# A two-layer hybrid block on one core: the delta net's 128 x 128 inverses built as two 64 x 64 diagonal blocks, and weight splits of the odd layer moved ahead

## What was changed

Blocks of 64 without transposes, and earlier splits.

In the rounds, X, its transpose, `lt`, `ct` and U hold only the two 64 x 64 diagonal blocks of each head: block b lies in partitions 64b to 64b + 63, four heads side by side, so a tile is 128 x 256. A product of four heads is eight products of 64 x 64 x 64, on the two diagonal quarters of the PE array in turn, into one bank. There are five rounds, s = 2 to 32. Each has C X (8 products), X + (X's part) as 16 products into one bank, where the identity times X adds the old X, and the product for XT (8). U carries the minus sign. Before the rounds, X is made once by eight products with the identity. The last level (s = 64) is the coupling of the two blocks: 4 products, ACT's copy, 4 products, and XT of 128 x 128 is put together by two ACT copies, one DVE memset and one DVE copy. The product with beta becomes three DVE operations that write the blocks apart. In the odd layer, four calls for splits are put ahead of the pointwise stretches on DVE and ahead of `q_high` on ACT.

PE, in `dn_pe`:

```diff
+    def dn_halves(self, d):
+        x, t = self.dn_flat(d, "X"), self.dn_flat(d, "XT")
+        return x[:, 0:256], x[:, 256:512], t[:, 0:256], t[self.half(d), 256:512]
...
+        def halves(use, f):
+            ap = self.psum(pe, use)
+            for h in range(4):
+                for b in range(2):
+                    last = f(self.half(b), slice(h * 64, h * 64 + 64), ap[self.half(b), h * 64:h * 64 + 64])
+            last.then_inc(*done("psum_full", use))
...
-            for s in self.LEVELS:
...
-                four(("dn_x", i, s), lambda h, o: pe.tr(o, w["XT"][:, h, :], ident))
-                yield
+            halves(("dn_x", i, 2), lambda r, c, o: pe.mm(o, XT[r, c], ident[r, r]))
+            yield
+            for s in self.LEVELS[:-1]:
...
-                four(("dn_u", i, s), lambda h, o: pe.mm(o, ct[:, h * P:(h + 1) * P], w["X"][:, h, :]))
+                halves(("dn_u", i, s), lambda r, c, o: pe.mm(o, ct[r, c], X[r, c]))
                 yield
...
-                four(("dn_y", i, s), lambda h, o: pe.mm(o, w["U"][:, h, :], w["XT"][:, h, :]))
+                def next_x(r, c, o):
+                    pe.mm(o, ident[r, r], X[r, c], True, False)
+                    return pe.mm(o, XT[r, c], U[r, c], False, True)
+                halves(("dn_x", i, 2 * s), next_x)
+                halves(("dn_y", i, s), lambda r, c, o: pe.mm(o, U[r, c], XT[r, c]))
                 yield
...
+                last = pe.mm(ap[two, c], off[:, c], X[one, c])
...
+                last = pe.mm(ap[one, c], U[two, c], XT[two, c])
```

DVE, in `dn_dve`:

```diff
-            v.tt(fl(w["lt"]), self.bank(("dn_bb", i)), fl(w["lt"]), ALU.mult).then_inc(*done("dve_drain", ("dn_bb", i)))
+            beta = h4(("dn_bb", i))
+            for r in (one, two):
+                v.tt(c4(lt)[r, :, :], beta[r, :, r], w["lt"][r, :, r], ALU.mult)
+            v.tt(c4(off), beta[one, :, two], w["lt"][one, :, two], ALU.mult).then_inc(*done("dve_drain", ("dn_bb", i)))
...
-                v.tt(fl(w["XT"]), fl(w["XT"]), self.bank(("dn_y", i, s)), ALU.subtract).then_inc(*done("dve_drain", ("dn_y", i, s)))
+                v.tt(XT, XT, self.bank(("dn_y", i, s))[:, 0:256], ALU.add).then_inc(*done("dve_drain", ("dn_y", i, s)))
...
+            v.memset(w["XT"][two, :, one], 0.0).then_inc(*done("dn_xt_zero", i))
...
+            v.copy(w["XT"][one, :, two], c4(self.bank(use)[one, 0:256])).then_inc(*done("dve_drain", use))
```

ACT, in `dn_act`:

```diff
-                a.act(fl(w["U"]), self.bank(use), ACT.Copy).then_inc(*done("act_drain", use))
+                a.act(U[r, 0:256], self.bank(use)[r, 0:256], ACT.Copy, scale=-1.0).then_inc(*done("act_drain", use))
+                if s == 64:
+                    a.wait_ge(*on("dve_drain", ("dn_y", i, 32)))
+                    for r in (one, two):
+                        a.act(w["XT"][r, :, r], XT[r, :].rearrange("p (h j) -> p h j", h=4), ACT.Copy)
+                    a.last.then_inc(*done("dn_xt_diagonal", i))
```

The odd layer, DVE (`odd_dve`, the same in the loop over `between`) and ACT (`odd_act`):

```diff
             for f in during:
+                self.lo_upto(v, "%s%d" % f)
                 next(work)
                 fill(*f)
...
             fill(*during[0])
+            self.hi_upto(a, "%s%d" % during[1])
             q_high(half, order, 0)
...
+            self.hi_upto(a, "%s%d" % between[0])
             q_high(half, order, 1)
```

More of the change, by code:

```diff
@@ L85 @@
           "dn_consts": [("dnsum", 8 * 8), ("dnmean", 4 * 4), ("tri0", P), ("tri1", P), ("after0", P), ("after1", P),
-                        *[(f"lev{d}_{s}", P) for d in range(2) for s in (1, 2, 4, 8, 16, 32, 64)]]}
+                        ("ident64", 64), *[(f"lev{d}_{s}", 64) for d in range(2) for s in (1, 2, 4, 8, 16, 32)]]}
 CAT = {}
@@ L143, in shape_constants @@
     c["after0"], c["after1"] = 1 - c["tri0"], 1 - c["tri1"]
[L144 to L149, removed]
+    j = np.arange(64)
+    c["ident64"] = (i[:, None] % 64 == j[None, :]).astype(float)
+    for s in (1, 2, 4, 8, 16, 32):
+        same = (i[:, None] % 64 // (2 * s)) == (j[None, :] // (2 * s))
+        first, first_j = (i // s) % 2 == 0, (j // s) % 2 == 0
+        c[f"lev0_{s}"] = (same & first[:, None] & ~first_j[None, :]).astype(float)
+        c[f"lev1_{s}"] = (same & ~first[:, None] & first_j[None, :]).astype(float)
     return {g: np.ascontiguousarray(np.concatenate([c[n] for n, _ in names], 1).astype(np.float32))
@@ L2429, with half, dn_flat @@
     LEVELS = (2, 4, 8, 16, 32, 64)
+    @staticmethod
+    def half(b):
+        return slice(64 * b, 64 * b + 64)
+    def dn_flat(self, d, name):
+        return self.x[:, 4 * d + ("lt", "X", "XT", "U").index(name), :]
+    def dn_halves(self, d):
+        x, t = self.dn_flat(d, "X"), self.dn_flat(d, "XT")
+        return x[:, 0:256], x[:, 256:512], t[:, 0:256], t[self.half(d), 256:512]
     def dn_pe(self, pe):
@@ L2440, in four @@
             last.then_inc(*done("psum_full", use))
+        def halves(use, f):
[4 more added lines that the diff above has]
+            last.then_inc(*done("psum_full", use))
         def steps(d, t, n):
             w, i = self.dn_w[d], (d, n)
+            X, XT, _, off = self.dn_halves(d)
+            U, one, two = self.dn_flat(d, "U"), self.half(d), self.half(1 - d)
             kt = self.dn_kc[:, :, t * P:(t + 1) * P] if t < 2 else self.dn_k[:, :, (t - 2) * P:(t - 1) * P]
@@ L2461, in steps @@
             yield
-            for s in self.LEVELS:
-                pe.wait_ge(*(on("dn_xt1", i) if s == 2 else on("dve_drain", ("dn_y", i, s // 2))))
-                four(("dn_x", i, s), lambda h, o: pe.tr(o, w["XT"][:, h, :], ident))
-                yield
+            pe.wait_ge(*on("dn_xt1", i))
+            halves(("dn_x", i, 2), lambda r, c, o: pe.mm(o, XT[r, c], ident[r, r]))
+            yield
+            for s in self.LEVELS[:-1]:
                 ct = self.tmp.at(("dn_ct", i, s))
@@ L2468, in steps @@
                 pe.wait_ge(*on("dn_ct", i, s))
-                four(("dn_u", i, s), lambda h, o: pe.mm(o, ct[:, h * P:(h + 1) * P], w["X"][:, h, :]))
+                halves(("dn_u", i, s), lambda r, c, o: pe.mm(o, ct[r, c], X[r, c]))
                 yield
                 pe.wait_ge(*on("act_drain", ("dn_u", i, s)))
-                four(("dn_y", i, s), lambda h, o: pe.mm(o, w["U"][:, h, :], w["XT"][:, h, :]))
-                yield
+                if s > 2:
+                    pe.wait_ge(*on("dve_drain", ("dn_y", i, s // 2)))
+                def next_x(r, c, o):
[3 more added lines that the diff above has]
+                halves(("dn_y", i, s), lambda r, c, o: pe.mm(o, U[r, c], XT[r, c]))
+                yield
+            pe.wait_ge(*on("act_drain", ("dn_x", i, 64)))
+            ap = self.psum(pe, ("dn_u", i, 64))
+            for h in range(4):
+                c = slice(h * 64, h * 64 + 64)
+                last = pe.mm(ap[two, c], off[:, c], X[one, c])
+            last.then_inc(*done("psum_full", ("dn_u", i, 64)))
+            yield
+            pe.wait_ge(*on("act_drain", ("dn_u", i, 64)))
+            pe.wait_ge(*on("dve_drain", ("dn_y", i, 32)))
+            ap = self.psum(pe, ("dn_y", i, 64))
+            for h in range(4):
+                c = slice(h * 64, h * 64 + 64)
+                last = pe.mm(ap[one, c], U[two, c], XT[two, c])
+            last.then_inc(*done("psum_full", ("dn_y", i, 64)))
+            yield
+            pe.wait_ge(*on("dn_xt_diagonal", i))
+            pe.wait_ge(*on("dn_xt_zero", i))
             pe.wait_ge(*on("dve_drain", ("dn_y", i, 64)))
@@ L2526, in dn_dve @@
         fl = lambda ap: ap.rearrange("p h j -> p (h j)")
-        m4 = lambda n: self.const(n).unsqueeze(1).to_broadcast([P, 4, P])
+        m4 = lambda n: self.const(n).unsqueeze(1).to_broadcast([P, 4, 64])
+        c4 = lambda ap: ap.rearrange("p (h j) -> p h j", h=4)
         h4 = lambda use: self.bank(use).rearrange("p (h j) -> p h j", h=4)
@@ L2532, in steps @@
             qt = t >= 2
+            _, XT, lt, off = self.dn_halves(d)
+            one, two = self.half(d), self.half(1 - d)
             last, b0, c = (P - 1 if d == 0 else 0), 8 + d * 4, w["cols"]
@@ L2549, in steps @@
             v.wait_ge(*on("psum_full", ("dn_bb", i)))
-            v.tt(fl(w["lt"]), self.bank(("dn_bb", i)), fl(w["lt"]), ALU.mult).then_inc(*done("dve_drain", ("dn_bb", i)))
+            beta = h4(("dn_bb", i))
+            for r in (one, two):
+                v.tt(c4(lt)[r, :, :], beta[r, :, r], w["lt"][r, :, r], ALU.mult)
+            v.tt(c4(off), beta[one, :, two], w["lt"][one, :, two], ALU.mult).then_inc(*done("dve_drain", ("dn_bb", i)))
             yield
             v.wait_ge(*on("dve_drain", ("dn_bb", i)))
-            v.tt(w["XT"], w["lt"], m4(f"lev{d}_1"), ALU.mult)
+            v.tt(c4(XT), c4(lt), m4(f"lev{d}_1"), ALU.mult)
             v.settle()
-            v.tt(w["XT"], m4("ident"), w["XT"], ALU.subtract).then_inc(*done("dn_xt1", i))
-            for s in self.LEVELS:
+            v.tt(c4(XT), m4("ident64"), c4(XT), ALU.subtract).then_inc(*done("dn_xt1", i))
+            yield
+            for s in self.LEVELS[:-1]:
```

(26 more changed lines are left out.)

## What the kernel has to compute

```python
lmat = jnp.where(strict, jnp.einsum('bhncd,bhnsd->bhncs', kb, k) * decay, 0.0)
rhs = jnp.concatenate([vb, kb * jnp.exp(gc)[..., None]], axis=-1)
sol = lax.linalg.triangular_solve(lmat, rhs, left_side=True, lower=True, unit_diagonal=True)
```

## The kernel as it stood

| what | value |
|---|---|
| runs: median (lowest to highest) | 3534.81 us (3530.66 to 3535.01) |
| profiled execution, its own time | 3527.18 us |
| its span, first to last instruction | 3525.4 us |
| mean granted clock of TensorE | 0.951 |
| busy share of the span | PE 91%, DVE 54%, ACT 34%, POOL 6% |

### Its profile

How to read it: one execution, slowest core, us unless ns; L and a number is a source line. 1 busy time by engine, 2 the same in 40 slices (tenths; PEclk the granted TensorE clock), 3 DMA queues, 4 the chain that set the end, 5 groups by cost and what they waited for, 6 DMA issues and landing times.

```text
span 3525.4 us, 37156 instructions
## 1 busy us (share of the span) xinstructions
PE 3215.8 (91%) x15078; PEld 2522.1 (72%) x15078; DVE 1914.1 (54%) x2652; ACT 1195.4 (34%) x1779; POOL 218.6 (6%) x195
## 2 busy tenths in 40 slices
PE   7999998999999999998889999699889898988886
PEld 5787766678786688874468888576568886767674
DVE  5546566555553443445758564525454444367774
ACT  4323334332332222233532222435533332332332
POOL 1000100000010000010010000000002121100001
PEclk9999999999999899998999999899989998979998
DMA  3333222243332132330034443331110001223321
GB/s 116 125 110 115 91 90 78 80 129 108 110 101 93 60 107 81 100 104 30 1 106 169 174 171 114 103 96 37 62 30 1 1 1 42 84 102 102 107 91 72
DMA packets 87026, 307.87 MB, mean 87 GB/s; under 512 B 8744, under 2 KB 22568, under 8 KB 84553
## 3 DMA queue, kind: packets, MB, share of 16 engines
q1 hardware_dynamic: 86856, 305.50, 26.8%
HBM read 290.79 MB, written 14.68 MB: 87 GB/s over the span
## 4 chain that ended last, share of the span: by engine, by line
PE 55%; DVE 9%; ACT 4%; issue 2%; POOL 0%; DMA 0%; POOLq 0%; DVEq 0%; ACTq 0%
PE bank L322 53%; PE bank L325 2%; DVE x_tiles L331 1%; DVE w_lo L331 1%; DVE hy_U L331 1%; ACT h_hi L328 1%; DVE tmp L339 1%; DVE hy_T L331 1%; ACT w_hi L328 1%; DVE rms L345 0%; ACT L328 0%; DVE rstd L345 0%; DVE h_lo L339 0%; DVE h_lo L331 0%; DVE rstd L331 0%
## 5 line engine op out<-in xcount | busy, mean ns | idle before, releaser
L322 PE MATMUL bank<-h_lo,w_hi 128*128 128x512 f32 x2504 | 1037.1, 414 | 138.7 <-DVE w_lo L331 88.7
L322 PE MATMUL bank<-h_hi,w_hi 128*128 128x512 f32 x2504 | 1012.9, 405 | 0.0
L322 PE MATMUL bank<-h_hi,w_lo 128*128 128x512 f32 x2504 | 1012.0, 404 | 0.0
L322 PEld LDWEIGHTS bank<-h_lo,w_hi 128*128 128x128 f32 x2504 | 483.8, 193 | 330.2 <-issue 142.2
L331 DVE TENSOR_TENSOR w_lo<-w_raw,w_hi 128x1024 fp32r<-128x1024 f32 (+1 forms) x426 | 550.4, 1301 | 283.7 <-ACT w_hi L328 275.5
L322 PEld LDWEIGHTS bank<-h_hi,w_lo 128*128 128x128 f32 x2504 | 483.9, 193 | 119.5
L322 PEld LDWEIGHTS bank<-h_hi,w_hi 128*128 128x128 f32 x2504 | 484.9, 194 | 112.6 <-issue 3.4
L328 ACT ACTIVATE w_hi<-w_raw 128x1024 fp32r<-128x1024 f32 (+1 forms) x426 | 458.9, 1093 | 212.3 <-PE bank L322 143.5
L331 DVE TENSOR_TENSOR tmp<-bank,rstd 128x512 f32<-128x512 f32 x96 | 66.2, 690 | 314.7 <-PE bank L322 314.7
L328 ACT ACTIVATE x_tiles<-bank 128x512 f32<-128x512 f32 x204 | 121.6, 597 | 263.2 <-PE bank L322 134.5
L331 POOL TENSOR_TENSOR rms<-rms,square 128x512 f32<-128x512 f32 x63 | 81.3, 1290 | 1727.5 <-ACT square L328 1727.5
(11 more groups left out here) (374 smaller groups left out, 4295.1 us busy)
## 6 DMA issues: line engine op xcount, KB each, us to landing
w_raw<-in_ffn_gate SPq DMA_DIRECT2D x88, 512.0 KB, 4.3
w_raw<-in_ffn_up SPq DMA_DIRECT2D x88, 512.0 KB, 3.6
w_raw<-in_ffn_down SPq DMA_DIRECT2D x64, 704.0 KB, 4.2
w_raw<-in_dft_f SPq DMA_DIRECT2D x24, 512.0 KB, 3.6
w_raw<-in_e_mod SPq DMA_DIRECT2D x24, 512.0 KB, 3.7
w_raw<-in_o_mod SPq DMA_DIRECT2D x24, 512.0 KB, 3.7
w_raw<-in_e_na SPq DMA_DIRECT2D x20, 512.0 KB, 3.6
w_raw<-in_e_dn SPq DMA_DIRECT2D x20, 512.0 KB, 3.6
```

The lines of the kernel that those rows point to most:

```text
L322: return self.issue(lambda e: e.matmul(out, lhs, rhs, start=start, stop=stop, **kw))
```

## A guess before measuring

PE was busy nearly nine tenths, waiting for DVE's sums and masks in the delta net and low parts of weight splits in the odd passes. 3534.8 - 56 (28 each) = 3479 us, range 3449 to 3530.

## Measured

The edit saved 1.7% of the run time.

The changed kernel takes **3473.0 us** (median of 4 runs, 3472.3 to 3480.8), the kernel before 3534.6 beside it: a ratio of 0.983, with a 95% interval from 0.982 to 0.985. The forecast was 3479, with a range from 3449 to 3530.

The account below looks back on a forecast made before the run.

Parts of the forecast that it names:

- The slot: Delta net on PE: two half records of 64 x 64 x 64 side by side cost 0.058 us, bounds 0.04 to 0.116.
- the first rival: Delta net: the two halves, writing one bank, take turns, a slot costs 0.116 us, total 3603 us; chance 0.15.
- The rival of a slot in between: Delta net: about 0.08 us a slot, round 6.0, only the odd layer's gain remains, 3507 us; chance 0.12.
- the lower end of the range: Delta net with 0.04 us a slot: round 4.07, tile pair 22.4, -58 us; with the odd layer 3449.
- the preparation: Delta net ahead of the rounds: beta +0.4 us each direction, halved first level and subtraction, earlier first C X: together -0.5.
- The round: Delta net, both directions: from one C X to the next 5.07 us, 0.27 less than before, with DVE's mask late.
- The tile pair: Delta net: 27.9 us against 32.1 by the sum of its parts, -4.2 us a pair.
- The slow clock of the first round stays: Delta net, a tile's first round: its loss of 3.4 us (8.78 - 5.34) was left unchanged.
- the -28 of the forecast: Delta net's whole gain: -4.7 us for each of 6 tile pairs, -28 us.
- The odd passes: Odd layer: earlier splits shorten DVE's chain, low parts done at 39.4 us, PE's end at 44.1; -7.1 us a pass.
- -28 us for four: Odd layer's whole gain: -7.1 us in each of four passes, -28 us, bounds -20 to -36.
- The sum: Whole kernel: -28 and -28 give 3471 us profiled; with the median 7.6 us above that, 3534.8 - 56 = 3479.

Follow-up runs that it names:

- the filled one: Changed kernel with next level's mask ahead of DVE's sum, ACT's drains ahead of its high parts, and idle identity products on PE before tile pairs; 3437.6 us.
- half_by_half: Changed kernel, where each group of products issues all first halves and then all second halves, in place of half beside half; 3550.9 us.
- drain_first: Changed kernel, where ACT drains the odd passes' projections ahead of the transform's high parts instead of behind them; 3469.4 us.

## Looking back

### Why the prediction was right, point by point

**The slot.** I took 0.058 us from the ratio of columns, between 0.04 and 0.116. Two rows at a granted clock of 1.00 measure it, one half by itself in the changed kernel and both halves together in the filled one:

```profile
2657.03 0.68 PE L324 MATMUL bank<-x_tiles 64*64 64x64 f32 x8 [0.59 <-ACT x_tiles L330]
```

```profile
2872.37 0.68 PE L324 MATMUL bank<-consts,x_tiles 64*64 64x64 f32 x16 [0.70 <-DVE x_tiles L333]
```

Eight records of one half take 0.68 us, and sixteen of both halves the same 0.68. Take off the 0.22 us that one record lasts, and 0.46 is left for eight slots: 0.058. The halves write one bank here, which decides the first rival: they do not take turns. The sentence of the Trainium skill's page "TensorEngine Tiling (Array Packing)", Gotcha 1: PSUM Pressure, that different row tiles cannot access one bank at the same time, differs from these rows, and the measurement decides; these two halves lie in different columns, too, and so in different partitions of the bank. Halves in one bank and the same columns were not tried. `half_by_half` shows the condition that I did not name: half beside half in the order of issue.

The rival of a slot in between was wrongly added up. By the forecast's own sum, 0.08 us gives a round of 1.33 + 3.84 + 1.14 = 6.3 us, not 6.0, and a total near 3519, not 3507; the 3507 belongs to a slot of some 0.073. And the lower end of the range leaves out the 0.5 us a pair of the preparation. Neither moves the forecast.

**The round** was put at 5.07 and lasts 5.16. The order sum, mask, next C X was right, with PE waiting 0.94 us, not "over 1"; the second sum starts 0.32 us behind its products, where the earlier trace rows had 0.25, and that is most of the difference.

**The tile pair.** From the first X product to `dn_w` I had 27.9 + 3.4 = 31.3. The last pair of the changed kernel, against the earlier trace rows:

```profile
2895.07 1.97 PE L324 MATMUL bank<-consts,x_tiles 64*64 64x64 f32 x32 [4.70 <-DVE x_tiles L333]
2896.83 1.67 PE L324 MATMUL bank<-x_tiles,tmp 64*64 64x64 f32 x32
2902.38 1.15 PE L324 MATMUL bank<-x_tiles,tmp 64*64 64x64 f32 x32 [0.94 <-DVE tmp L333]
...
2924.70 1.49 PE L324 MATMUL bank<-x_tiles,dn_kb 128*128 128x128 f32 x11
```

29.63 us, and 30.0 on the mean of six. The step that was off is "The slow clock of the first round stays", with its loss left at 3.4: X takes 1.76 in place of 1.15, the first round 5.55 in place of 5.16, so the loss is 1.0 here and 1.4 on the mean. Other terms were too small, and took most of that back. Over six pairs, against the -28 of the forecast:

- the smaller loss in the first round: 12 us more gain;
- four rounds, 0.09 longer each, and the last round with what follows it, 6.84 and not 6.43: 4.6 us less gain;
- the preparation (beta products to X), put at -0.5 a pair: it went from 5.02 to 5.35 in the two context pairs and from 9.59 to 9.33 in the others, 2.6 us less gain;
- the kernel before: its mean pair took 35.3 us and not the last one's 35.49, 1.4 us less gain.

That gives the -31.9 that D and the window show. So the forecast of -28 is near because errors of 12 and of 8.6 us worked against each other.

**The odd passes.** The chain of the first pass held to a tenth: low parts done at 39.4 forecast, 39.4 measured (the split at 3124.41 as zero), DVE's sum at 44.35 forecast (PE's end at 44.1, and 0.25), 44.4 measured; -7.1 a pass forecast, -7.0 measured. The step that was off is "-28 us for four": the passes gained 7.0, 6.7, 5.7 and 6.5 us, and why the third gained least was not followed up. That ACT would be late at two points, and that PE would wait some 2 us for `hy_q_lo`, is what the trace shows (1.28 and 2.38).

**The sum** of the two was -56 forecast, -57.8 measured in the windows and -54.6 in the profiled executions. The medians are 61.5 apart because the 7.6 us that I added between the profiled execution and the median of before have hardly a counterpart: the changed kernel's profiled execution, 3472.6, lies at its own median. That is why 3473 lies 6 us under the forecast; it says nothing on the mechanism.

### What to carry to other kernels

Before halving products, look up the order in which the halves are issued: half beside half ran at two records a slot, four of one ahead of four of the other too, while eight or sixteen ahead of as many lost about half of the overlap. When a round gets shorter, ask what DVE does between the last product and the next one: an operation that depends on nothing new belongs ahead of the wait, and moving it gave 26.0 us here, where the change's whole delta net part gave 31.9. And judge a small edit by its stretch, from one instruction to another, and part by part: D and O with the same code agreed within 0.2 us where whole runs differed by 5 (in one kernel a fall of the clock made it 0.9), and in `drain_first` a sum that came out right hid one pass of four in which the edit gave nothing.

### What I had not expected of the hardware

The granted clock fell to 0.50 for a whole tile pair of `half_by_half`, rounds of 10.9 us with PE busy for 9.97 of them, and was back at 1.00 for the next pair. In the filled kernel the fall moved rather than went: 1.00 in the first round, and 0.50 for 3.4 us behind `dn_w` in four of the six pairs. And an operation of DVE on 256 columns went from 0.42 to 1.15 us beside POOL's products.
